# A three-layer transformer kernel: modulation columns, value products and block 1's later work regrouped around the first expert gathers

**Profile.** How to read it: one execution, slowest core, us unless ns; L and a number is a source line. 1 busy time by engine, 2 the same in 40 slices (tenths; PEclk the granted TensorE clock), 3 DMA queues, 4 the chain that set the end, 5 groups by cost and what they waited for, 6 DMA issues and landing times.

```text
span 2098.4 us, 27287 instructions
## 1 busy us (share of the span) xinstructions
PE 1668.7 (80%) x10706; PEld 1388.1 (66%) x10706; DVE 1211.0 (58%) x3085; ACT 935.6 (45%) x1352; POOL 652.2 (31%) x629
## 2 busy tenths in 40 slices
PE   7987678657689787568887765767986888999998
PEld 5456557656668586456757654557883887688694
DVE  2898866776885556974555688654544334252212
ACT  2115644545555634554564445555653343243000
POOL 4943424334433223433333333542231321000000
PEclk9998788856799887779999767888997989999999
DMA  9959999999999999999999999999999999875975
GB/s 363 375 198 418 393 366 411 415 415 393 415 400 414 413 401 413 413 406 415 413 414 413 407 409 417 412 400 401 407 412 391 423 422 403 274 280 203 362 257 201
DMA packets 190591, 795.19 MB, mean 379 GB/s; under 512 B 14168, under 2 KB 32208, under 8 KB 121856
## 3 DMA queue, kind: packets, MB, share of 16 engines
q0 software_dynamic: 76144, 544.55, 63.4%
q1 hardware_dynamic: 113744, 248.26, 31.9%
q10 hardware_dynamic: 576, 0.66, 0.1%
HBM read 792.37 MB, written 1.05 MB: 378 GB/s over the span
## 4 chain that ended last, share of the span: by engine, by line
PE 44%; DMA 31%; DVE 15%; ACT 5%; POOL 3%; issue 3%; DVEq 0%; SPq 0%; ACTq 0%
PE bank L409 33%; DMA arena<-in_uv,eidx 22%; PE bank L719 10%; DVE arena L2317 6%; DMA ring<-in_w_in_2r 4%; DMA ring<-in_peer_w_q 3%; POOL arena L1567 3%; ACT arena L1582 2%; DMA ring<-in_w_out 2%; DVE y_tok L2243 1%; ACT L1582 1%; DVE y_tok L2239 1%; DVE y_tok L2279 0%; DVE y_tok L2280 0%; ACT mid_region L1582 0%
## 5 line engine op out<-in xcount | busy, mean ns | idle before, releaser
L719 PE MATMUL bank<-ident,arena 128*128 128x128 f32 x4096 | 654.2, 325 | 308.6 <-ACT arena L1582 308.5
L1567 POOL DMA_INDIRECT arena<-in_uv,eidx x512 | 553.1, 1080 | 1074.6 <-PE bank L719 955.1
L2317 DVE CUSTOM_DVE_ANT_0 arena<-arena,x_tok 128x1024 f32<-128x1024 f32 x512 | 619.9, 1224 | 415.1 <-DMA arena<-in_uv,eidx 411.3
L719 PEld LDWEIGHTS bank<-ident,arena 128*128 128x128 f32 x4096 | 580.7, 170 | 380.2 <-ACT arena L1582 366.6
L1582 ACT ACTIVATE arena<-arena,coef 128x1024 f32<-128x1024 f32 x512 | 559.6, 1141 | 99.9 <-DVE coef L2328 99.6
L409 PE MATMUL bank<-xT,ring 128*128 128x128 f32 (+3 forms) x3872 | 461.6, 287 | 39.3 <-DMA ring<-in_peer_w_q 17.0
L409 PEld LDWEIGHTS bank<-xT,ring 128*128 128x128 f32 (+2 forms) x3872 | 444.1, 192 | 55.4 <-DMA ring<-in_peer_w_q 17.7
L1582 ACT ACTIVATE glu<-dots 128x2 f32<-128x2 f32 x256 | 51.9, 203 | 557.7 <-DVE dots L2317 556.0
L409 PE MATMUL bank<-ring,xT 128*128 128x512 f32 (+3 forms) x384 | 157.6, 563 | 9.5 <-DMA ring<-in_w_in_2r 7.0
L1582 ACT ACT_TABLE_LOAD x123 | 157.8, 1283 | 3.0 <-PEq L2960 0.8
L409 PE MATMUL bank<-ring,mid_region 128*128 128x512 f32 (+2 forms) x424 | 127.0, 463 | 17.4 <-DMA ring<-in_w_out 16.0
(11 more groups left out here) (301 smaller groups left out, 1169.5 us busy)
## 6 DMA issues: line engine op xcount, KB each, us to landing
ring<-in_w_in_2r SPq DMA_DIRECT2D x16, 2048.0 KB, 21.5
ring<-in_peer_w_q SPq DMA_DIRECT2D x14, 2048.0 KB, 29.4
ring<-in_w_ffn_down SPq DMA_DIRECT2D x10, 2048.0 KB, 9.1
arena<-in_w_ada SPq DMA_DIRECT2D x9, 2048.0 KB, 17.2
ring<-in_ple_w_gate SPq DMA_DIRECT2D x8, 2048.0 KB, 25.1
ring<-in_a_w_in SPq DMA_DIRECT2D x6, 2048.0 KB, 22.8
ring<-in_w_ffn_gate SPq DMA_DIRECT2D x8, 1408.0 KB, 11.8
ring<-in_w_ffn_up SPq DMA_DIRECT2D x8, 1408.0 KB, 11.4
```

What stands on the lines that cost most here:

```text
L719: ins = nc.tensor.matmul(bank(f"pe{l}_{tb}_{c // 4}")[:, (c % 4) * P:(c % 4 + 1) * P], gath[:, s, D + c * P:D + (c + 1) * P], ident[:, :], ...
L1567: pool.indirect_dma_start(gath[:, i % SLOTS, :], None, a["uv"], bass.IndirectOffsetOnAxis(ap=eidx[:, tb, i:i + 1], axis=0)).then_inc(sem(f ...
L2317: v.tensor_tensor_reduce(out=gath[:, s, 0:D], in0=gath[:, s, 0:D], in1=xt[:, tb, :], scale=1.0, scalar=0.0, op0=ALU.mult, op1=ALU.add, acc ...
```

**Old kernel.**

- time, median of 3: 2103.09 us (2100.06 to 2108.21)
- profiled execution: time, span: 2100.16 us, 2098.4 us
- PE, DVE, ACT, POOL busy: 80%, 58%, 45%, 31%
- DMA: 795.19 MB, mean 379 GB/s
- gathers (L1567): 512, 544.55 MB, 63.4% of the DMA engines' time
- chain that ended last, by engine: PE 44%, DMA 31%, DVE 15%, ACT 5%, POOL 3%, issue 3%

**Task.**

```python
def mlstm_mixer(x, w_in, b_if, hn_g, w_out):
    proj = x @ w_in          # q, k (512 wide each), v (1024), gates (2 x 8), og (1024)
    ...
    h = mlstm(q, k, v, gates)                     # causal, per head
    out = sigmoid(og) * norm(h)
    return out @ w_out

def peer_ffn(x, w_q, sub_keys, u, v):
    q = (xt @ w_q).reshape(T, PEER_HEADS, 2, PEER_HALF)
    s = jnp.einsum('thcd,hcnd->thcn', q, sub_keys)
    ...                                           # top 16 of 16 x 16 pairs: expert_idx, gates
    ub = jnp.take(u, eb, axis=0)
    act = gelu(jnp.einsum('thkd,td->thk', ub, xb))
    vb = jnp.take(v, eb, axis=0)
    return jnp.einsum('thk,thkd->td', gb * act, vb)

# reference()
x = layer_norm(ALPHA * x + mlstm_mixer(x, ...)); x = layer_norm(ALPHA * x + peer_ffn(x, ...)); ...
mod = jax.nn.silu(c) @ w_ada + b_ada              # used by the third layer only
```

**Change tried.** In the prefix, the values of token block 1 (`v_1_0`, `v_1_1`) leave the mLSTM of block 0: the first is computed after the two PEER heads, the second in slot 1. The two gate products of 8 rows each go to one bank, in turn. Of the seven modulation columns that the prefix handled, one goes through the ring and five pass one arena area one after another, each load after the sum of the one before; the seventh (`ADA_FAR[2]`) is loaded and computed in the second window. For `ADA_FAR[1]`, in slot 2, and for `ADA_FAR[2]`, TensorE does the whole product (`ada_direct`), without VectorE's eight steps. The arena area freed takes the two halves of the value weights, so that gather groups 1, 2 and 3 of the first window wait for the last reader of their places. Block 1's gated heads, output and norm come four slots later, the first window has four slots more, and its plan is another. GpSimd issues its first two quarter loads of modulation columns before it waits for the gates. The lead of five slots stays.

```diff
@@ -61,6 +61,8 @@
 ADA_GATES = (10, 11)
+ADA_LAST = 2
+ARENA_HOLDERS = {1: "v_1_0", 2: "v_1_1", 3: f"ada{ADA_FAR[1]}"}
 SLOT = 4096
...
@@ -89,8 +91,9 @@
 M_END = M_START[-1] + 5
-M_OUT = M_END + 4
-M_NORM = M_OUT + 2
+M_TURN = M_END + 5
+M_OUT = M_TURN + 1
+M_NORM = M_OUT + 4
 SECOND_PQ = M_NORM + 4
...
@@ -126,8 +129,8 @@
-PLAN = ((FIRST_SLOTS, 5, per_group("10101011102111101010222211111010"
-                                  "10101021101010101010101110210000", 5)),
+PLAN = ((FIRST_SLOTS, 5, per_group("10101011102111101010112111212111"
+                                  "11111111101010101010101111210000", 5)),
         (NEXT_SLOTS[0], 0, per_group("10101010102222222122222222222222"
...
@@ -278,8 +281,9 @@
     A = dict(og0=c(H, 128), h0=c(H, 128), hT0=c(KC, P))
-    far = [c(KC, 512) for _ in range(3)]
+    c(D)
+    values_w = [c(KC, 512) for _ in range(TB)]
+    far = c(KC, 512)
     c = carve(work[:, 2304:4096])
...
@@ -442,14 +446,32 @@
-        def ada_far(i, j, summed=None):
+        def ada_far(j, summed=None, vector=True):
             after = None
...
                 after = (bank_full[b], k + 1)
-            aux(far[i], rows(a["w_ada_2"][0], j * 512, 512), f"ada_far{j}", after)
+            aux(far, rows(a["w_ada_2"][0], j * 512, 512), f"ada_far{j}", after)
+            if vector:
+                ada_order.append(j)
+                ada_at[j] = (far, sem(f"ada_far{j}"), 16)
+        def ada_ring(j):
+            rec = load_slot(rows(a["w_ada_2"][0], j * 512, 512), KC, 512)
+            s = rec["slot"]
             ada_order.append(j)
-            ada_at[j] = (far[i], sem(f"ada_far{j}"), 16)
+            ada_at[j] = (ring[:, s, :].rearrange("p (k n) -> p k n", k=KC), slot_loaded[s], rec["loaded"])
+            ada_rec[j] = rec
+        def ada_direct(j, w):
+            pe.wait_ge(sem("silu_c"), 1)
+            o = open_(f"ada{j}")
+            for k in range(KC):
+                ins = mm(o[:, :], scT[:, k:k + 1].broadcast_to([P, P]), w[:, k, :], k == 0, k == KC - 1)
+            close(ins, f"ada{j}")
+        def value_w(half):
+            aux(values_w[half], rows(win, A_V + half * 512, 512), f"v_loaded{half}")
...
@@ -530,24 +554,27 @@
         ahead = {nm: load_slot(rows(win, c0, 512), KC, 512) for nm, c0 in (("q", 0), ("k", H * QK))}
-        ada_far(0, ADA_COLS[0])
-        ahead["v0"] = load_slot(rows(win, A_V, 512), KC, 512)
-        featT("gi", w, xT, slice(0, H), KC, m=H)
-        featT("gf", w, xT, slice(H, 2 * H), KC, m=H)
-        last_use(rec, "gf")
-        ahead["v1"] = load_slot(rows(win, A_V + 512, 512), KC, 512)
-        for i in (1, 2):
-            ada_far(i, ADA_COLS[i])
+        ada_far(ADA_COLS[0])
+        ada_ring(ADA_COLS[1])
+        o = open_("gates")
+        for k in range(KC):
+            for e in range(2):
+                ins = mm(o[32 * e:32 * e + H, 0:T], w[:, k, e * H:(e + 1) * H], xT[:, k, :], k == 0, k == KC - 1)
+        close(ins, "gates")
+        last_use(rec, "gates")
+        value_w(0)
         pe.wait_ge(sem("consts"), 1)
...
                 featT(f"{nm}{ch}", w, xT, slice(ch * P, (ch + 1) * P), KC)
-                if nm == "k" and ch == 1:
-                    ada_sum(ADA_COLS[0])
-                    ada_far(0, ADA_COLS[3], ADA_COLS[0])
             last_use(rec, f"{nm}3")
-            ahead[f"og{x}"] = load_slot(rows(win, A_O + x * 512, 512), KC, 512)
+        ada_sum(ADA_COLS[0])
+        ada_far(ADA_COLS[2], ADA_COLS[0])
+        value_w(1)
+        for half in range(2):
+            ahead[f"og{half}"] = load_slot(rows(win, A_O + half * 512, 512), KC, 512)
+        out_w = {0: load_slot(rows(a["a_w_out"][0], 0, 512), KC, 512)}
         pe.wait_ge(sem("gates"), 1)
...
@@ -597,6 +622,12 @@
         close(mm(o[:, 0:KC], ln_rows[96:96 + KC, :], ident[96:96 + KC, 96:96 + KC]), "gcol")
+        def values(tb, half):
+            if tb == 0:
+                pe.wait_ge(sem(f"v_loaded{half}"), 16)
+            tok(f"v_{tb}_{half}", xT, values_w[half], cols(tb), 512, KC)
+        values(0, 0)
         for ch in range(4):
...
@@ -607,15 +638,9 @@
                     close(ins, f"mS0_{p}")
-        for half in range(2):
-            w, rec = taken(ahead[f"v{half}"])
-            for tb in range(TB):
-                tok(f"v_{tb}_{half}", xT, w, cols(tb), 512, KC)
-                if tb != half:
-                    ada_sum(ADA_COLS[1 + half])
-                    ada_far(1 + half, ADA_FAR[half], ADA_COLS[1 + half])
-            last_use(rec, f"v_1_{half}")
-            out_w[half] = load_slot(rows(a["a_w_out"][0], half * 512, 512), KC, 512)
+        ada_sum(ADA_COLS[1])
+        out_w[1] = load_slot(rows(a["a_w_out"][0], 512, 512), KC, 512)
+        values(0, 1)
         for half in range(2):
...
@@ -623,29 +648,31 @@
             m_out(0, g, lambda h, s: A["tm0"][:, h % 2, h // 2, :])
-        ow = [taken(ahead[f"og{half}"]) for half in range(2)]
...
             nm = f"og_{tb}_{half}"
-            tok(nm, xT, ow[half][0], cols(tb), 512, KC, ks=ks)
+            w, rec = taken(ahead[f"og{half}"])
+            tok(nm, xT, w, cols(tb), 512, KC, ks=ks)
             if tb == 1:
                 held.add(place[nm][0])
                 if ks[-1] == KC - 1:
-                    last_use(ow[half][1], nm)
+                    last_use(rec, nm)
         gated(0, 0)
+        ada_sum(ADA_COLS[2])
+        ada_far(ADA_COLS[3], ADA_COLS[2])
+        aux(lnp[:, :, :], a["lnp"][0, 0], "lnp")
         gated(0, 1)
-        ada_sum(ADA_COLS[3])
-        ada_far(0, ADA_FAR[2], ADA_COLS[3])
         gated(1, 0, range(0, 4))
...
         gated(1, 0, range(4, 8))
+        pq_first = load_slot(rows(a["peer_w_q"][0], 0, 512), KC, 512)
         out0(0, 0)
+        ada_sum(ADA_COLS[3])
+        ada_far(ADA_FAR[0], ADA_COLS[3])
         out0(0, 1)
-        aux(lnp[:, :, :], a["lnp"][0, 0], "lnp")
-        ada_sum(ADA_FAR[0])
         gated(1, 1)
+        keys = load_slot(a["keysT"][0].unsqueeze(1), 1, 2048)
...
@@ -678,17 +705,13 @@
         transposes("xT1", xt, KC, 0, x_ready[0], X_MIX)
-        ada_sum(ADA_FAR[1])
         await_T("xT1", 0)
-        w, rec = take(rows(a["peer_w_q"][0], 0, 512), KC, 512)
-        keys = load_slot(a["keysT"][0].unsqueeze(1), 1, 2048)
+        w, rec = taken(pq_first)
         for h in range(UH):
...
             close(ins, f"pq_head{h}")
-            if h == 0:
-                ada_sum(ADA_FAR[2])
             moved(pe, f"pq_head{h}")
...
@@ -698,8 +721,9 @@
         last_use(rec, "pq_head1")
-        for half in range(2):
-            held.discard(place[f"og_1_{half}"][0])
+        ada_sum(ADA_FAR[0])
+        ada_far(ADA_FAR[1], ADA_FAR[0], vector=False)
+        values(1, 0)
...
@@ -927,6 +951,14 @@
             for i in range(FIRST_SLOTS):
+                if i == 1:
+                    values(1, 1)
+                if i == ADA_LAST:
+                    pe.wait_ge(sem(f"ada_far{ADA_FAR[1]}"), 16)
+                    ada_direct(ADA_FAR[1], far)
+                if i == 4:
+                    for half in range(2):
+                        held.discard(place[f"og_1_{half}"][0])
                 for s, j in ((1, 1), (9, 2), (JOINT - 4, 3)):
...
@@ -970,6 +1002,11 @@
                     ada_pool_sum(ADA_POOL[i])
+                if tb == 0 and i == len(ADA_POOL):
+                    j = ADA_FAR[2]
+                    w, rec = take(rows(a["w_ada_2"][0], j * 512, 512), KC, 512)
+                    ada_direct(j, w)
+                    last_use(rec, f"ada{j}")
                 yield nm
...
@@ -1493,13 +1530,13 @@
+        pool.wait_ge(sem("silu_c"), 1)
+        ada_quarter(0)
+        ada_quarter(1)
         pool.wait_ge(sem("gates"), 1)
...
             pool.dma_start(dst, src).then_inc(sem("small"), 16)
-        pool.wait_ge(sem("silu_c"), 1)
-        ada_quarter(0)
-        ada_quarter(1)
         for n, (j, q) in enumerate(quarters):
...
@@ -1562,6 +1599,9 @@
                 pool.wait_ge(sem("row_free"), r * PAIRS + (k + 1) * GRP)
+                if r == 0 and k in ARENA_HOLDERS:
+                    b, n = place[ARENA_HOLDERS[k]]
+                    pool.wait_ge(bank_full[b], n + 1)
                 for e in range(GRP):
...
@@ -1809,9 +1850,13 @@
                         m_exp(A["tm1"], 2 + g)
+                if i == 2:
+                    values(1, 1)
+                    for half in range(2):
+                        evac(f"og_1_{half}", A["og"][1][:, half * 4:half * 4 + 4, :], split(4), fn=ACT.Sigmoid)
                 if i == M_END + 1:
                     sqrt(8)
-                if i == M_END + 4:
+                if i == M_TURN + 1:
                     evac_heads(1)
...
@@ -2126,12 +2174,12 @@
         v.memset(A["v"][:, :, :, 128:129], 1.0).then_inc(sem("v_ones"), 1)
-        ps = full(dve, "gi")
-        free(v.tensor_scalar(A["ig"], ps[0:H, 0:T], A["bif"][:, 0:1], None, ALU.add), "gi")
-        ps = full(dve, "gf")
-        free(v.tensor_scalar(A["xf"], ps[0:H, 0:T], A["bif"][:, 1:2], None, ALU.add), "gf")
-        moved(dve, "gi")
```

(60 more changed lines are left out.)

**After the run.** Slower: a run takes 0.53% more time than it did.

The changed kernel takes 2113.72 us (median of 11 runs; 2100.35 for the kernel before, also of 11): a ratio of 1.0053 with an interval of 1.0043 to 1.0063. By that ratio it is slower by about 11 us (the two medians lie 13.4 us apart), where 12 us less were forecast. The profiled execution has a span of 2114.1 us.

What follows compares the result with a forecast made beforehand. TensorE was taken to bound the prefix and full DMA queues the time behind the first gather. 17 us gained less 5 for a column load made about 12 us off 2103: 2091 us predicted, range 2074 to 2106.

Steps and rivals of the forecast that it cites:

- What the new plan of slots gives or takes I put at nothing.: Whole changed schedule: the new order of slots was taken to neither gain nor lose time, 0 us.
- The first gather about 17 us earlier: Prefix: 14 us of value products leave TensorE's chain, perhaps 3 us more; first gather near 131 us instead of 147.99.
- the way to the other side: Prefix waits for og and output weights, later TensorE work delays block 1's choice: about 2110 us; slower given 0.12.
- Transfers rather than TensorE set the pace there.: Around the first gathers: three products of 7 us move to TensorE, but transfers limit, so no cost was counted.
- The 12 us of TensorE time that were free between 136 and 176 us: Around the first gathers, kernel before: TensorE's free time, set against the three moved products of 7 us each.
- 5 us for the column that now loads inside the full stretch: Full-queue stretch, 300 to 450 us: one 2 MB column loads there, costing 5 us at 412 GB/s.

**Why the prediction was wrong.**

The main cause of the measured slowdown is a wait for a PSUM bank that the prediction did not look for. PSUM banks are opened in turn, and the change opens them another number of times in the first window, so that at the start of the second window the sum of a modulation column on TensorE falls on the very bank in which block 0's expert sum has just been closed. TensorE stands 7.54 us there, with transposes behind it that would free arena places, and gather 136, counted from 0, starts 14.4 us late where gather 128 was 2.7 us late. With only the count of banks moved on by two, the changed kernel took 2106.31 us, a ratio to the kernel before of 1.0011 (0.9991 to 1.0031) instead of 1.0053 (1.0043 to 1.0063), so 0.42% or about 9 of the 11 us; the same collision put into the kernel before cost it 0.29%, about 6 us. The Trainium skill's page "PSUM — Partial Sum Buffer" says under "Engine vs sequencer instructions" that matmuls start and complete in program order; the trace agrees, for the transposes of the next two gathers start right behind the waiting sum, at 548.26 us.

That explains why the kernel was slower and not level. Why it was not faster has another cause: the head start of the gathers was lost at once, at about 12 us. Forecast and measurement lie some 23 us apart, and these two make up most of it.

Point by point:

- "What the new plan of slots gives or takes I put at nothing." This step failed, and it made the kernel slower: it covered the order of the banks too, which cost about 9 us.
- The first gather about 17 us earlier: right in mechanism, 13 us in size (134.93 against 147.99 us). The prefix has a 5.78 us wait of TensorE for the second half of the value weights, which SyncE could issue only at 42.63 us, behind the first column's sum, and the product behind that wait took 9.26 us where such a product takes 7.03: about 8 us together. That is more than the 4 us that were missing; what gained the rest back was not taken apart. A wait of this kind, for the og and output weights, was named as the way to the other side, for about 2110 us. That this is close to the measured time is luck: the loads of the prefix cost only this much, and the bank was not in it.
- "Transfers rather than TensorE set the pace there." This failed, and it cost the forecast its gain. At the first groups the pace is set by TensorE's order: eight gathers fill the arena, two groups wait for products that still read their places, and nothing more can be fetched before the first transposes, which stand behind three moved products of 7 to 9.5 us and behind a load. From the first gather to the first transposes it took 41.5 us, where it was 18.3. The queues were only 71% busy between 136 and 176 us, and the ninth gather issued 10.8 us later than before, not 17 earlier. The 12 us of TensorE time that were free between 136 and 176 us in the kernel before did not help, because 6.97 of them were one wait for VectorE that ended at 148.48 us, just as the first gather issued.
- The load that TensorE waited for was not in the sum. The next query weights took 23.65 us from issue to landing, while a 2 MB column and the first gathers went with them. With the banks right and this load ahead of the column's, the kernel took 2099.26 us (ratio 0.9989, against 1.0011 without that edit). With the banks right and the three products cut to an eighth, which leaves out part of the computation, it took 2100.2 us (0.9990); with all of it, 2091.74 us (0.9953). Each alone gives 0.2%, which the intervals do not separate from nothing; both give 0.58% or 12 us, and against the kernel before that is 0.47%, about 10 of the 13 us of head start. From the first gather to the first transposes it was 40.0 us with the banks right, 35.2 with the load ahead, 32.9 with short products and 23.1 with both: the two limits stand behind each other, and taking one away uncovers the other.
- 5 us for the column that now loads inside the full stretch: no run shows it by itself. With both limits gone the kernel was 10.0 us ahead at gather 136 (527.71 us), before the column's product at 551.93 us, and 7.3 us at gather 176 (651.06) and 7.7 at gather 256 (906.78), so 2 to 3 us may have gone there; but this lead swings by nearly as much elsewhere (7.4 at gather 127 and 12.0 at gather 132). The kernel was not run without the column, so its price stays open.

That the kernels with short products work with other rows for block 1 leaves their times a little uncertain; the gathers and their bytes are the same in number. Whether the collision costs the kernel before, with 6 us, really less than the changed kernel, with 9, is not settled either: the intervals (1.0012 to 1.0046 there; 1.0043 to 1.0063 against 0.9991 to 1.0031 here) leave room for one price.

**What to carry to other kernels.**

When work is moved in a kernel that hands out buffers in turn, write down which buffer each later open gets, before and after: a shift by a few opens can put a wait in a place that the diff never touches. When a pipeline's start is brought forward, follow the first unit of it to the first buffer that is given back, and count all that stands in the same engine's order before that point, loads included; only then is a head start a gain. An engine's mean free time in a stretch says nothing about that.

**What the runs showed of the hardware.**

A 2 MB load took 23.65 us to land when another 2 MB load was issued just ahead of it and four gathers of 1 MB were issued 5 to 9 us after it; from 129 to 153.5 us the queues carried 350 GB/s in all. At the 412 GB/s of full queues the two loads by themselves would take about 10 us, by estimate. Issued ahead of the other load, at 127.17 us in the kernel with short products and this load first, the same 2 MB held TensorE up no longer when it came to them at 142.51 us, so they had landed within 15.3 us. So in the changed kernel the load was not served ahead of the gathers issued after it. The Trainium skill's page "DMA: Bandwidth & Descriptors" says under "Queues, rings and completion order" that each DMA engine takes turns between the queues that have work for it; the trace agrees, with 23.65 us instead of those 10.

The value product that ran in that time took 9.53 us, where the same product just before it took 7.03. The granted clock of the changed kernel shows why. It was 1.00 from 105 to 136 us, the full level of 2.4 GHz; then TensorE stood 2.86 us for VectorE, and for the first 5 us of this product, from 140.79 to 145.80 us, it was 0.51, the lower level of 1.2 GHz, and 1.00 again for the rest (stretch, its us, busy PE, PEld, DVE, ACT, POOL; granted clock, DMA share, GB/s):

```profile
136.00:150.00 14.00, 11.14 (x29) 5.38 (x28) 12.94 (x49) 2.73 (x4) 2.86 (x4) 0.76 1.03 408
140.79:145.80 5.01, 5.01 (x6) 2.19 (x7) 4.70 (x17) 0.00 (x0) 0.00 (x0) 0.51 1.00 404
145.80:150.32 4.52, 4.52 (x11) 1.72 (x9) 3.96 (x10) 0.00 (x0) 0.00 (x0) 1.00 1.04 422
150.00:176.00 26.00, 21.14 (x109) 16.37 (x108) 3.66 (x20) 7.84 (x11) 3.75 (x4) 0.87 0.54 193
```

Behind the 3.16 us wait for the query weights it is the same: that half of the queries took 6.60 us, at a mean clock of 0.56, and the next half 3.73 us at 1.00. So each of the two waits cost nearly as much again behind it, 2.5 and 2.9 us.

The last row is the stretch after 150 us, in which two pairs of gathers are issued: the queues fall to 54% while TensorE works through the queries, the column's product and what else stands ahead of the transposes.
